# The causal mask of differential attention as a selection on GpSimd instead of two mask matmuls, with one norm put behind the selections

### Which function is being tuned?

```python
bias = -slopes[:, None, None] * dist                 # dist = query position - key position
s = jnp.einsum('bhmqd,bhmkd->bhmqk', qb, k) * scale + bias[None, :, None]
s = jnp.where(dist >= 0, s, -jnp.inf)                # the causal mask
p = jax.nn.softmax(s, axis=-1)
a = p[:, :, 0] - lam * p[:, :, 1]
o = jnp.einsum('bhqk,bhkd->bhqd', a, v)
do = rmsnorm(do, diff_subln[l]) * (1.0 - lam_init)   # per head, over its 128 values
```

### Which lines change?

The mask matmuls go, and the constant `umask` with its load. The scores raise `d_sc` in every unit. Behind the exponential of a diagonal unit POOL runs one `affine_select` in place on the triangle of both maps (128 partitions, 2 x 128 columns, bf16): where the query lies before the key it writes zero. It raises a new semaphore `d_msk`, and the values of a diagonal unit wait for that instead of `d_exp`. POOL's stream becomes a loop over steps: the selections of the two units of the step, then the norm that `norm_at` places there. The norm of blocks 1 to 3 of a head stands behind step p, two steps after the block's last step, as DVE's part does; that of block 0 stands four steps after it, so that it comes behind the selections of steps 4 and 5.

```diff
+def pool_diff_mask(pool, t, s, g):
+    h, u = divmod(g, NU)
+    qb, kt = UNITS[u]
+    j = kt - 4 * qb
+    if h < 8 and j >= 0:
+        pool.wait_ge(s.d_exp, g + 1)
+        p = t.d_P[g % 4][:, :, 128 * j:128 * j + 128]
+        pool.affine_select(out=p, in_=p, pattern=[[0, 2], [1, 128]], compare_op=ALU.is_ge, fill=0.0, base=0,
+                           channel_multiplier=-1).then_inc(s.d_msk, 1)
...
+def norm_at(p):
+
+    e = epi_at(p - 4)
+    if e is not None and e % 4 == 0:
+        return e
+    e = epi_at(p - 2)
+    return e if e is not None and e % 4 else None
...
 def pool_diff(pool, d, t, s):
     r_transposed(pool, s)
     pool.wait_ge(s.r_nbf, 64)
     pool.wait_ge(s.r_gtd, 64)
     pool_diff_clear(pool, t, s, 0)
...
+    for p in range(8 * NS + 2):
+        for g in (2 * p, 2 * p + 1):
+            pool_diff_mask(pool, t, s, g)
+        e = norm_at(p)
+        if e is not None:
+            pool_diff_norm(pool, d, t, s, e)
...
-    if j < 0:
-        i.then_inc(s.d_sc, 1)
-
-
-def pe_diff_mask(pe, t, s, g):
-    qb, kt = UNITS[g % NU]
-    j = kt - 4 * qb
-    if j >= 0:
-        for m in range(2):
-            i = pe.matmul(t.ps[2 * (g % 2) + m][:, 128 * j:128 * j + 128], lhsT=t.idb[:, :], rhs=t.umask[:, :], start=False,
                           stop=True)
-        i.then_inc(s.d_sc, 1)
+    i.then_inc(s.d_sc, 1)
...
-    pe.wait_ge(s.d_exp, g + 1)
+    if kt >= 4 * qb:
+        pe.wait_ge(s.d_msk, 16 * h + 4 * qb + kt - 4 * qb + 1)
+    else:
+        pe.wait_ge(s.d_exp, g + 1)
```

More of the change, by code:

```diff
@@ L22 @@
 LAM_INIT = 0.8 - 0.6 * float(np.exp(-0.3 * 0))
-NEG = -30000.0
 FG = [(0, 256)] + [(256 + g * 512, 512) for g in range(5)]
@@ L164, in pool_setup @@
     pool.dma_start(out=t.idb[:, :], in_=d.ident).then_inc(s.const_b, 16)
-    pool.dma_start(out=t.umask[:, :], in_=d.um).then_inc(s.const_b, 16)
 def x_banks(t, k):
@@ L899, in pe_ret @@
 def pe_ret(pe, t, s):
-    pe.wait_ge(s.const_b, 32)
+    pe.wait_ge(s.const_b, 16)
     pe_ret_proj(pe, t, s, 0, (0, 1))
@@ L1181, in pool_diff_clear, with pool_diff_norm @@
     pool.memset(t.d_V[k][:, :, 128:129], 1.0).then_inc(s.d_z, 1)
+def pool_diff_mask(pool, t, s, g):
[7 more added lines that the diff above has]
+                           channel_multiplier=-1).then_inc(s.d_msk, 1)
+def pool_diff_norm(pool, d, t, s, e):
+    h, qb = divmod(e, 4)
+    pool.wait_ge(s.d_var, e + 1)
+    pool.tensor_tensor(out=t.d_rms[:, :], in0=t.d_vr[:, :], in1=t.nhalf[:, 0:4], op=ALU.pow).then_inc(s.d_pow, 1)
+    pool.wait_ge(s.d_pow, e + 1)
+    pool.tensor_tensor(out=t.d_o[:, :, :], in0=t.d_o[:, :, :],
+                       in1=t.d_rms[:, :].rearrange("p (a b) -> p a b", b=1).to_broadcast([128, 4, 128]),
+                       op=ALU.mult).then_inc(s.d_scl, 1)
+    pool.wait_ge(s.d_scl, e + 1)
+    if e >= 2:
+        pool.wait_ge(s.d_dt[e % 2], 16 * (e // 2))
+    pool.tensor_tensor(out=t.d_n[e % 2][:, :, :], in0=t.d_o[:, :, :],
+                       in1=t.sublnB[:, :].rearrange("p (a b) -> p a b", a=1).to_broadcast([128, 4, 128]),
+                       op=ALU.mult).then_inc(s.d_nrm, 1)
+    if qb == 2 and h + 2 < 8:
+        pool_diff_load(pool, d, t, s, h + 2)
+    if e == 27:
+        pool_merge_load(pool, d, t, s, 0)
+def norm_at(p):
[4 more added lines that the diff above has]
+    return e if e is not None and e % 4 else None
 def pool_diff(pool, d, t, s):
@@ L1292, in pe_diff_scores @@
         i = pe.matmul(banks[m][:, off:512], lhsT=t.d_K[k][half[m], kk], rhs=t.d_Q[k][half[m], q], start=True,
-                      stop=j < 0 and h >= N_EXT)
+                      stop=h >= N_EXT)
     if h < N_EXT:
@@ L1343, in pe_diff @@
             pe_diff_scores(pe, t, s, 2 * p)
-            pe_diff_mask(pe, t, s, 2 * p)
         if p == 0:
@@ L1354, in pe_diff @@
             pe_diff_scores(pe, t, s, 2 * p + 1)
-            pe_diff_mask(pe, t, s, 2 * p + 1)
         if p >= 1:
@@ L1836, in dram @@
     d.m01 = din("c_mask01", [128, 128])
-    d.um = din("c_umask", [128, 128])
     d.qx = din("c_qx", [N_EXT, 6, S], BF16)
@@ L1862, in memory @@
     t.m01 = al("m01", [128, 128], F32)
-    t.umask = al("umask", [128, 128], BF16)
     t.sublnB = al("sublnB", [128, 128], F32)
@@ L1974, in semaphores @@
     s.d_z, s.d_mset, s.d_pj, s.d_ev, s.d_sc, s.d_exp, s.d_pv = (one(n) for n in ("d_z", "d_mset", "d_pj", "d_ev", "d_sc", "d_exp", "d_pv"))
-    s.d_scl, s.d_e, s.d_oall, s.d_o_, s.d_sq, s.d_var, s.d_pow, s.d_nrm = (one(n) for n in ("d_scl", "d_e", "d_oall", "d_o_", "d_sq", "d_var", "d_pow", "d_nrm"))
+    s.d_msk, s.d_scl, s.d_e, s.d_oall, s.d_o_, s.d_sq, s.d_var, s.d_pow, s.d_nrm = (one(n) for n in ("d_msk", "d_scl", "d_e", "d_oall", "d_o_", "d_sq", "d_var", "d_pow", "d_nrm"))
     s.d_tr, s.d_dst, s.d_ali, s.d_dt = one("d_tr"), one("d_dst"), two("d_ali"), two("d_dt")
@@ L2030, in host_consts @@
     c["c_mask01"] = (r[None, :] >= r[:, None]).astype(np.float32)
-    c["c_umask"] = np.where(r[None, :] < r[:, None], NEG, 0.0).astype(np.float32)
     p = np.arange(S, dtype=np.float64)
```

1 line of the change is left out of this document (removed).

### What did one profiled run look like?

One profiled execution on the slowest core, in us unless ns is written; L12 is line 12 of the kernel. 1 busy time (PEld: TensorE's weight loads), 2 busy tenths in 40 slices (PEclk: granted clock), 3 DMA queues, 4 the chain that ended last, 5 costly groups with the idle time before them and its releaser, 6 DMA issues.

```text
span 2369.8 us, 38360 instructions; the slowest of 8 cores (2361.6 to 2369.8 us)
## 1 busy us (share of the span) xinstructions
PE 2250.6 (95%) x13632; PEld 1109.6 (47%) x13632; DVE 1005.2 (42%) x1714; ACT 823.6 (35%) x1183; POOL 332.3 (14%) x337
## 2 busy tenths in 40 slices
PE   4899999998999999989999999899999999999986
PEld 3444444443444444445556565344444444444433
DVE  3423142446566666643343333222237342245255
ACT  4410101135444444346567776111115301110222
POOL 1100000122011111222223323000012000000011
PEclk6899999999999999999999999999999999999988
DMA  9855543741025523212222214988750224231002
GB/s 225 117 83 78 72 67 59 107 54 18 21 46 85 85 56 52 50 56 34 33 33 33 38 29 65 232 198 210 213 143 9 40 33 71 36 54 19 1 28 115
DMA packets 183655, 177.59 MB, mean 75 GB/s; under 512 B 81512, under 2 KB 162408, under 8 KB 178864
## 3 DMA queue, kind: packets, MB, share of 16 engines
q0 software_dynamic: 111088, 85.01, 26.8%
q1 hardware_dynamic: 72384, 90.13, 12.9%
HBM read 226.56 MB, written 20.97 MB: 104 GB/s over the span
## 4 chain that ended last, share of the span: by engine, by line
PE 87%; DVE 5%; DMA 3%; issue 2%; POOL 1%; ACT 1%; DVEq 0%; POOLq 0%; SPq 0%; ACTq 0%
PE psum L587 13%; PE psum L559 12%; PE psum L565 12%; PE psum L894 9%; PE psum L1322 5%; PE psum L1529 5%; PE psum L891 4%; PE psum L1516 4%; PE psum L1265 4%; PE psum L1292 3%; PE psum L1269 2%; PE psum L1545 2%; PE psum L1580 2%; DMA xs<-x 2%; PE psum L430 1%
## 5 line engine op out<-in xcount | busy, mean ns | idle before, releaser
L559 PE MATMUL psum<-hT,wA 128*128 128x512 bf16 x1408 | 334.1, 380 | 6.6 <-DVE hT L253 3.3
L617 ACT ACTIVATE sa<-psum 128x512 bf16<-128x512 f32 x176 | 104.7, 596 | 671.3 <-PE psum L559 671.3
L565 PE MATMUL psum<-hT,wA 128*128 128x512 bf16 x1408 | 332.6, 379 | 0.0
L627 DVE TENSOR_TENSOR actb<-psum,sa 128x512 bf16<-128x512 f32 x176 | 121.4, 691 | 475.9 <-PE psum L565 465.6
L587 PE MATMUL psum<-actb,wB 128*128 128x512 bf16 x1408 | 321.1, 388 | 2.0 <-DVE actb L627 2.0
L636 DVE SCALAR_TENSOR_TENSOR xT<-psum,gatef,xT 128x512 f32<-128x512 f32 x256 | 191.8, 750 | 128.1 <-PE psum L587 114.2
L587 PEld LDWEIGHTS psum<-actb,wB 128*128 128x128 bf16 x1408 | 139.9, 100 | 180.7 <-issue 27.7
L1379 ACT ACTIVATE d_P<-psum,abias 128x1024 bf16<-128x1024 f32 x200 | 194.2, 986 | 73.2 <-PE psum L1307 37.2
L559 PEld LDWEIGHTS psum<-hT,wA 128*128 128x128 bf16 x1408 | 136.9, 98 | 172.0 <-issue 10.3
L565 PEld LDWEIGHTS psum<-hT,wA 128*128 128x128 bf16 x1408 | 137.8, 98 | 166.4 <-issue 0.5
L1322 PE MATMUL psum<-d_V,d_P 128*128 128x129 bf16 x2176 | 178.0, 222 | 4.3 <-DVE d_oall L1407 4.1
(11 more groups left out here) (151 smaller groups left out, 2664.3 us busy)
## 6 DMA issues: line engine op xcount, KB each, us to landing
m_g<-ret_sp SPq DMA_DIRECT2D x32, 1024.0 KB, 5.5
wA<-w_ffn_in POOLq DMA_DIRECT2D x20, 1024.0 KB, 15.9
wC<-w_cond POOLq DMA_DIRECT2D x14, 1024.0 KB, 9.2
wB<-w_ffn_out POOLq DMA_DIRECT2D x10, 1024.0 KB, 15.1
m_din<-diff_sp SPq DMA_DIRECT2D x12, 768.0 KB, 8.1
xs<-x SPq DMA_DIRECT2D x16, 512.0 KB, 11.5
ret_sp<-r_gst SPq DMA_DIRECT2D x16, 512.0 KB, 2.7
out<-ost SPq DMA_DIRECT2D x16, 512.0 KB, 2.7
```

What stands on the lines that cost most here:

```text
L559: a = pe.matmul(pa[:, :], lhsT=wa[:, kc, ft * 128:(ft + 1) * 128], rhs=t.hT[:, kc, tsl(tb)], start=kc == 0, stop=kc == KC - 1)
L565: b = pe.matmul(pb[:, :], lhsT=wb[:, kc, ft * 128:(ft + 1) * 128], rhs=t.hT[:, kc, tsl(tb)], start=kc == 0, stop=kc == KC - 1)
L627: dve.tensor_tensor(out=t.actb[c % 2][:, ft, tsl(tb)], in0=t.ps[2 + n % 2][:, :], in1=t.sa[n % 2][:, :], op=ALU.mult).then_inc(s.f_act[i], 1)
```

### How long did it take before?

| | us |
|---|---|
| median of 3 runs | 2370.6 (2370.59 to 2370.62) |
| the profiled execution, its own time | 2371.3 |
| span of its slowest core (core 3) | 2369.8 |
| spans of the eight cores | 2361.6 to 2369.8 |
| PE busy | 2250.6 (95%) |
| DVE, ACT, POOL busy | 1005.2, 823.6, 332.3 |
| attention stage, core 3 | about 1015 to 1471 |

### Faster or slower?

The kernel needs nearly the same time, 0.17% less.

| | before | changed |
|---|---|---|
| median, us | 2370.6 | 2367.11 |
| ratio of the times, 95% interval | | 0.9983 [0.9976, 0.9991] |
| profiled execution, us (span) | 2371.3 (2369.8, core 3) | 2367.64 (2366.1, core 2) |
| mean span of the eight cores, us | 2365.6 (11 runs, taken beside experiments 9 and 10) | 2360.5 (17 runs) |
| slowest core above that mean, us | 3.8 | 4.6 |

The account below looks back on a forecast made before the run. PE was taken to set the attention stage's pace, with ACT pacing the last head's end. Terms -12.1 + 4.4 + 0.4 + 1.0 + 0.3 = -6.0 us gave a forecast of 2364.6 us, range 2361 to 2373.

Parts of the forecast that it names:

- The start: Stage's start: first selection waits behind POOL's three clears, PE stands still, then runs at half clock; +4.4 us (+2.9 to +5.6).
- The selection: On POOL: 0.6 us each, hand-over from exponential to values 0.89 us; block 3 of heads 3 to 6 loses 0.1 us each.
- the last head's +1.0: Last head, where ACT sets the pace: values of unit 319 start 0.89 us after their exponential instead of 0.14; +1.0 us.
- The pairs: Mask matmul pairs on PE: 0.12 us each, 101 of 128 count, 12.1 us off.
- POOL and DVE on one path: Step 1 of a head: selections meet DVE's L1417 and L1420, one holding up the other; +0.3 us, 2.5 by the skill's rule.
- my sign of being wrong: DVE's L1417 and L1420 taking longer than 0.75 and 0.69 us would show the forecast wrong.
- The norm of block 0: Put behind block 1's selections, it ends near 1333.1 in head 5, 0.6 us before DVE needs `d_o`; costs nothing.
- The weight loads behind e = 27: Four POOL loads until 1434.41 precede head 7's first block 1 selection, done by 1435.15; its values started at 1436.31; free.
- 2: Rival: the first selection must fetch its code, some 6 us more before PE's first values; 2371 us, chance 0.07.
- 1: Rival: slow selections make the values wait; 2367 to 2374 us for 0.75 to 1.2 us, chance 0.27; beyond, 0.08.
- 3: Rival: larger saving; waits for DVE shrink, clock does not fall, selection 0.3 us; -9.5 us, 2361.1 us, chance 0.13.
- 4: Rival: the change does not do what it says, something behind the masks setting PE's time; chance under 0.02.

Follow-up runs that it names:

- experiments 9 and 10: 192 already met waits added to PE's stream ahead of the stage: 9 in the changed kernel, ratio 0.9981; 10 in that of experiments 2, 5, 6 together, 2356.29 us.
- Experiment 2: Changed kernel with the selections of units 0, 1 and 2 put ahead of POOL's three clears: stage 446.2 us against 450.2, ratio to before 0.9968.
- experiment 5: Experiment 2's kernel with the four diagonal units of the last head's block 3 masked on PE again: stage 445.6 us against 446.2.
- Experiment 1: Changed kernel without its 128 selections, values waiting for the exponential, mask left out: stage 443.5 us against 450.2, one run 2357.3 us.
- experiment 6: Experiment 2's kernel with DVE's join and mean square of block 0 a step later, behind the piece's copy: stage 442.2 us against 446.2.
- experiment 8: Kernel before with only the norm of block 0 moved four steps after the block, masks on PE, no selection: stage 455.3 us against 455.5.
- experiment 3: Changed kernel with the norm of block 0 at its old place, ahead of the second block's selections: stage 477.0 us against 450.2, one run 2391.8 us.
- experiment 4: Changed kernel with every selection done twice, the second behind the first: stage 457.4 us against 450.2, one run 2370.9 us.

### Why was the prediction right, and where it was not?

- **What bounds the kernel** held: PE's stream shrank by the pairs, POOL's 52 us more hardly show.
- **The start**: the mechanism in full, wait and half clock; +3.8 for +4.4. Experiment 2 took it away.
- **The selection**: the size failed. I took the value nearest to the product with two inputs; the clears pointed to 0.3 to 0.4, and it was 0.41, next to that. With a hand-over of 0.68 us in place of 0.89 the +0.4 us for block 3 of heads 3 to 6 is 0, and the last block's share of the last head's +1.0 is the 0.6 us of experiment 5.
- **The pairs**: that a removed pair is worth 0.12 us was right (in core 3 the starts on the two sides of a removed pair of heads 1 to 6 lie 0.122 us closer). That 101 of them would count was the step that failed. I let the chain of DVE and POOL take back 15 pairs in heads 3 to 7, 1.8 us, because only there had I seen PE wait. It acts in heads 1 and 2 as well: in every head from 1 to 7 the accumulators come 0.11 to 0.19 us later, and a piece after step 4 another 0.22 or 0.23. Heads 1 and 2 gained 2.6 us where I had 3.8, and 2.8 in cores without a pause; the chain has 0.7 of the difference (core 3). That it was just in time there before is my reading, not shown. Experiment 1 measures the whole, 12.0 us for 128 pairs with no selection in the way and 11.2 like with like, and experiment 6 shows the chain as the cause of what PE loses before the piece. For the accumulators no run takes the chain away.
- **POOL and DVE on one path**: my sign of being wrong came true in part: L1435, the old L1420, is up to 0.81 us long, 0.12 more than before, while L1432, the old L1417, keeps its 0.74 (see the last section). Against experiment 1 the accumulators come 0.04 to 0.12 us later in each of heads 1 to 7, some 0.6 us in all on core 3, where I had +0.3. The rows of L861 held the size already: in the kernel before a power that starts 0.08 us into a row of L1017 of 0.43 us takes 0.75 us in place of 0.55, so it is held up 0.20 and not the 0.34 that was left of that row.
- **The norm of block 0** costs nothing: shown by experiment 8 and by 0.97 us in hand where I had 0.6. That it is needed was said; what it would cost without was not, and experiment 3's expectation left out the clock.
- **The weight loads behind e = 27** are free, as forecast: PE has no wait for a selection there.
- **The sum**: -6.0 against -5.4 in the stage. Two errors of opposite sign met in it, about +1.9 us in heads 1 to 6, in good part the chain, and -1.3 for the start, the rest of head 0, the end and the contention. That the sum came so near is luck in part. To reach the metric I subtracted the sum from one execution's time. That assumes that all cores move alike; the mean of the cores moved by 5.1 us and the slowest by 4.0. What sets a core's place among the eight stays open: experiment 9 speaks against the pauses as its main cause, and the clock in the last head is 1.2 us of it.
- **The rivals**: 2 did not occur. 1 did not either, and experiment 4 shows it lies 0.6 us of hand-over away. 3 was wrong with its shrinking waits: they grew. 4 (the change does not do what it says) has a grain of truth: over a fifth of the pairs' time, and over a quarter like with like, never reached the stage's end.
- **The chances**: a gain over 0.2% had 0.51, within 0.2% had 0.41. The measured 0.17% is of the second kind, so the likelier of the two did not come.

### What carries over to other kernels?

When work is taken off the engine that sets the pace, each chain on other engines that meets it once per period takes back what exceeds its slack, also where no wait shows yet; compute that slack from the timeline in each period rather than count waits. A new hand-over through a third engine is cheap where the consumer already lags, and dear at the two ends of the stage and wherever its queue holds something long; put it ahead of the long work. And price a standstill of PE of some microseconds with the slower clock behind it: in experiment 3 the time lost beyond the waits was two thirds of them again. Before a median over cores is trusted to a microsecond, look whether the clock fell in the same places in both kernels.

### What did the hardware show that I had not expected?

**DVE with two SBUF inputs and POOL on SBUF hold each other up, both ways.** In the changed kernel the selection starts at 1314.81 and L1435 at 1314.95; they would overlap by 0.27 us, and L1435 takes 0.81 us in place of 0.69, 0.12 longer. In experiment 6 L1438 starts first at 1317.29, the selection at 1317.63; they would overlap by 0.35, and it is the selection that takes 0.20 longer, 0.61 us. Over the eight cores of both traces the second one is longer by the overlap less about 0.15 us (0.18 us of overlap: 0.73; under 0.13: nothing); no overlap here is above 0.35 us. The Trainium skill (SBUF — State Buffer, Who interferes with whom) has a DVE instruction with two SBUF inputs contend with a GpSimd instruction that reads SBUF, calls the port pair that they share an exclusive lock, and says that the order of issue decides who blocks; the whole length of an instruction it states for DVE's 2-port modes. The traces agree on the order, and on the length once the first 0.15 us of the later one are set aside; the 2.5 us that the rule gave in the prediction did not come because a selection of 0.41 us that starts 0.14 us ahead leaves little to wait for.

**A selection is cheap**: 256 elements of bf16 per partition, in place, in 0.41 us, and the first is no longer than the others. The Trainium skill (GPSIMD Engine Reference, Instruction dispatch) has 6 us for a first call of freshly loaded code; no selection shows it here.

**PE pauses for up to 2.1 us inside its stream with nothing to wait for** (1.9 in the changed kernel, 2.1 in experiment 3), in some cores and not in others, and not at all once 192 instructions are added far ahead (experiments 9 and 10). That it lacks instructions then is my reading.
